# Routing chain with a scan, one fused placement, counts ahead of ranks and later gates; two small tiles placed behind the large ones

### What does this kernel compute?

```
def chunk_gmlp(h, w_in, v_gain, w_s, b_s, w_out):
    u, v = split(gelu(h @ w_in))
    sv = einsum('gts,bcsgd->bctgd', w_s * causal, rmsnorm(v, v_gain)) + b_s.T[:, :, None]
    return (u * sv) @ w_out

def hier_moe(h, ...):
    g_sel = argmax(g_logits)                  # group of a token
    p_group = softmax(g_logits)[g_sel]
    top_p, top_i = top_k(softmax(e_logits of that group), 2)
    gates = p_group * top_p / sum(top_p)
    order = argsort(expert of each of the 2048 (token, choice) pairs)
    counts = bincount(expert); padded = counts rounded up to 128
    dest = padded_start[expert] + rank of the pair within its expert
    y = (silu(xb @ w1[e]) * (xb @ w3[e])) @ w2[e]      # blocks of 128 rows
    return sum over the two choices of gates * y
```

### What does the change do?

In the routing stage: `ones` and `before` are made by GpSimd instead of VectorE; the four additions that mask the groups become one; the arithmetic on `pair` and `count` moves from the head of the chain to the place where VectorE waits for TensorE; TensorE computes the counts before the ranks and signals each; the prefix sum over 32 experts, ten instructions, becomes one scan; the placement `fe` and the selection by `one1`/`one2` take fewer and in part longer instructions; the table is written to `slots` directly. The four instructions that finish the gates move to the start of the experts' stage, with a new tile `share` (32 bytes per partition) declared behind `yo`. In the gMLP's second half the tile `bs` (32 bytes per partition) is declared behind the large tiles instead of between them. Blocks that only moved are cut.

```diff
-        bs = sb("bs", [P, GM_GROUPS])
...
+        bs = sb("bs", [P, GM_GROUPS])
...
+        steps, from_last = sb("steps", [P, NE]), sb("from_last", [P, NE])
...
-        gm, pg, se = sb("gm", [P, NT]), sb("pg", [P, NT]), sb("se", [P, NT])
-        m1, m2, r1, r2 = (sb(n, [P, NT]) for n in ("m1", "m2", "r1", "r2"))
+        gm, se = sb("gm", [P, NT]), sb("se", [P, NT])
+        m1, m2, r2 = (sb(n, [P, NT]) for n in ("m1", "m2", "r2"))
-        one1, one2 = sb("one1", [P, NT, NE]), sb("one2", [P, NT, NE])
+        chosen = sb("chosen", [P, 2, NT, NE])
+        one1, one2 = (chosen[:, c] for c in range(2))
...
-        cnt, ov, c1, c2, c3 = (sb(n, [P, NE]) for n in ("cnt", "ov", "c1", "c2", "c3"))
...
+                nc.gpsimd.memset(ones[:], 1.0).then_inc(before_ready, 1)
+                pool.wait_ge(upto_in, 16)
+                nc.gpsimd.tensor_tensor(before[:], upto[:], core.ident[:], ALU.subtract).then_inc(before_ready, 1)
                 nc.gpsimd.memset(xg[:], 0.0).then_inc(cleared, 1)
...
+                pe.wait_ge(before_ready, 2)
                 pe.wait_ge(both_ready, 1)
+                for t in range(NT):
+                    last = nc.tensor.matmul(pc[:], ones[:], both[:, t], start=t == 0, stop=t == NT - 1)
+                last.then_inc(ranked, 1)
                 for t in range(NT):
                     for i in range(t):
                         nc.tensor.matmul(pr[:, t], ones[:], both[:, i], start=i == 0, stop=False)
                     last = nc.tensor.matmul(pr[:, t], before[:], both[:, t], start=t == 0, stop=True)
-                for t in range(NT):
-                    last = nc.tensor.matmul(pc[:], ones[:], both[:, t], start=t == 0, stop=t == NT - 1)
                 last.then_inc(ranked, 1)
...
-                nc.scalar.activation(r1[:], m2[:], ACT.Exp).then_inc(exp_out, 1)
+                nc.scalar.activation(gates[:, :, 1], m2[:], ACT.Exp).then_inc(exp_out, 1)
...
-                link(v.memset(ones[:], 1.0))
-
+                link(v.tensor_tensor(lg[:], logits[:], over_tiles(bias[:], NL), ALU.add))
...
+                by_group = lambda x: x.rearrange("p t (g e) -> p t g e", g=NG)
+                link(v.tensor_tensor(by_group(el[:]), by_group(lg[:, :, NG:NL]), over[:, :, 0:NG].unsqueeze(3).to_broadcast([P, NT, NG, EPG]), ALU.add))
+                dve.wait_ge(exp_out, 1)
+                link(v.tensor_reduce(se[:], f4b[:], AX.X, ALU.add))
+                link(v.reciprocal(gates[:, :, 0], se[:]))
+
...
+                link(v.tensor_tensor(m2[:], m2[:], m1[:], ALU.subtract))
+                dve.sem_inc(exp_in, 1)
+                link(v.tensor_tensor(both[:], one1, one2, ALU.add))
+                dve.sem_inc(both_ready, 1)
+
+                v.memset(steps[:], 1.0)
+                v.tensor_scalar(from_last[:], crow[:, C_EIDX:C_EIDX + NE], -1.0, float(NE - 1), ALU.mult, ALU.add)
                 dve.wait_ge(pair_ready, 2)
                 v.tensor_copy(count[:], count_i[:])
                 link(v.tensor_scalar(part_i[:, 1], pair[:], 15, None, ALU.bitwise_and))
                 link(v.tensor_scalar(part_i[:, 0], pair[:], 4, None, ALU.logical_shift_right))
                 link(v.tensor_copy(part[:], part_i[:]))
                 link(v.tensor_scalar(part[:, 0], part[:, 0], 16.0, -float(NO_ROW), ALU.mult, ALU.add))
-                dve.wait_ge(upto_in, 16)
...
-                link(v.tensor_tensor(before[:], upto[:], core.ident[:], ALU.subtract))
-                link(v.tensor_tensor(lg[:], logits[:], over_tiles(bias[:], NL), ALU.add))
...
-                link(v.tensor_tensor(fe[:, :, 0:NG], over_tiles(crow[:, C_GDESC:C_GDESC + NG], NG), each(r2[:], NG), ALU.is_equal))
-                link(v.tensor_scalar(over[:, :, 0:NG], fe[:, :, 0:NG], -1.0, -NEG, ALU.add, ALU.mult))
-                for g in range(NG):
-                    link(v.tensor_tensor(el[:, :, g * EPG:(g + 1) * EPG], lg[:, :, NG + g * EPG:NG + (g + 1) * EPG], over[:, :, g:g + 1].to_broadcast([P, NT, EPG]), ALU.add))
-                dve.wait_ge(exp_out, 1)
-                link(v.tensor_reduce(se[:], f4b[:], AX.X, ALU.add))
-                link(v.reciprocal(pg[:], se[:]))
...
-                link(v.tensor_tensor(m2[:], m2[:], m1[:], ALU.subtract))
-                dve.sem_inc(exp_in, 1)
-                link(v.tensor_tensor(both[:], one1[:], one2[:], ALU.add))
-                dve.sem_inc(both_ready, 1)
-                dve.wait_ge(exp_out, 2)
-                link(v.tensor_scalar(r2[:], r1[:], 1.0, None, ALU.add))
-                link(v.reciprocal(r2[:], r2[:]))
-                link(v.tensor_tensor(gates[:, :, 0], r2[:], pg[:], ALU.mult))
-                link(v.tensor_tensor(gates[:, :, 1], gates[:, :, 0], r1[:], ALU.mult))
 
                 dve.wait_ge(ranked, 1)
-                link(v.tensor_copy(rank[:], pr[:]))
-                link(v.tensor_copy(cnt[:], pc[:]))
-                link(v.tensor_copy(whole_i[:], rank[:]))
+                link(v.tensor_scalar(cnt_i[:], pc[:], float(P - 1), float(P), ALU.add, ALU.max))
+                link(v.tensor_scalar(cnt_i[:], cnt_i[:], P.bit_length() - 1, None, ALU.logical_shift_right))
+                link(v.tensor_scalar(ov[:], cnt_i[:], -1.0, None, ALU.add))
+                link(v.tensor_tensor_scan(a[:], steps[:], ov[:], 0.0, ALU.mult, ALU.add))
+                link(v.tensor_tensor(c3[:], a[:], ov[:], ALU.subtract))
+                link(v.tensor_tensor(c3[:], c3[:], from_last[:], ALU.add))
+
+                dve.wait_ge(ranked, 2)
+                v.scalar_tensor_tensor(rank[:], pr[:], 64.0, over_tiles(crow[:, C_EIDX:C_EIDX + NE], NE), ALU.mult, ALU.add)
+                link(v.tensor_copy(whole_i[:], pr[:]))
                 link(v.tensor_scalar(whole_i[:], whole_i[:], P.bit_length() - 1, None, ALU.logical_shift_right))
                 link(v.tensor_copy(q[:], whole_i[:]))
-
-                link(v.tensor_scalar(cnt[:], cnt[:], float(P - 1), float(P), ALU.add, ALU.max))
-                link(v.tensor_copy(cnt_i[:], cnt[:]))
-                link(v.tensor_scalar(cnt_i[:], cnt_i[:], P.bit_length() - 1, None, ALU.logical_shift_right))
-                link(v.tensor_copy(ov[:], cnt_i[:]))
-                link(v.tensor_scalar(ov[:], ov[:], -1.0, None, ALU.add))
-
-                link(v.tensor_copy(c1[:], ov[:]))
-                a, b = c1, c2
-                for step in (1, 2, 4, 8, 16):
-                    link(v.tensor_copy(b[:, 0:step], a[:, 0:step]))
-                    link(v.tensor_tensor(b[:, step:NE], a[:, step:NE], a[:, 0:NE - step], ALU.add))
-                    a, b = b, a
-
-                link(v.tensor_tensor(c3[:], a[:], ov[:], ALU.subtract))
-                link(v.tensor_tensor(c3[:], c3[:], crow[:, C_EIDX:C_EIDX + NE], ALU.subtract))
-                link(v.tensor_scalar(c3[:], c3[:], float(NE - 1), None, ALU.add))
-                link(v.tensor_scalar(over[:], q[:], 1.0, None, ALU.min))
-                link(v.tensor_tensor(fe[:], q[:], over_tiles(c3[:], NE), ALU.add))
-                link(v.tensor_tensor(fe[:], fe[:], over[:], ALU.mult))
-                link(v.tensor_tensor(fe[:], fe[:], over_tiles(crow[:, C_EIDX:C_EIDX + NE], NE), ALU.add))
-
-                link(v.scalar_tensor_tensor(flat(rank[:]), flat(q[:]), -float(P), flat(rank[:]), ALU.mult, ALU.add))
-                link(v.scalar_tensor_tensor(flat(fe[:]), flat(rank[:]), 64.0, flat(fe[:]), ALU.mult, ALU.add))
-                for c, one in enumerate((one1, one2)):
-                    link(v.tensor_tensor(one[:], one[:], fe[:], ALU.mult))
-                    link(v.tensor_reduce(dest[:, :, c], one[:], AX.X, ALU.add))
+                v.scalar_tensor_tensor(rank[:], q[:], -(64.0 * P - 1.0), rank[:], ALU.mult, ALU.add)
+                link(v.scalar_tensor_tensor(over[:], q[:], 1.0, over_tiles(c3[:], NE), ALU.min, ALU.mult))
+                link(v.tensor_tensor(fe[:], rank[:], over[:], ALU.add))
+                link(v.tensor_tensor(chosen[:], chosen[:], fe[:].unsqueeze(1).to_broadcast([P, 2, NT, NE]), ALU.mult))
+                link(v.tensor_reduce(dest[:].rearrange("p t c -> p c t"), chosen[:], AX.X, ALU.add))
                 link(v.tensor_copy(dest_i[:], flat(dest[:])))
                 link(v.tensor_scalar(at_i[:, 0], dest_i[:], 6, None, ALU.logical_shift_right))
                 link(v.tensor_scalar(at_i[:, 1], dest_i[:], 63, None, ALU.bitwise_and))
@@ -1008,8 +993,7 @@
                 link(v.tensor_copy(more[:], more_f[0:1, :]))
                 dve.wait_ge(tabled, 1)
                 link(v.tensor_copy(table[:], ptab[:, 0]))
-                link(v.scalar_tensor_tensor(table[:], ptab[:, 1], float(NO_ROW), table[:], ALU.add, ALU.add))
-                link(v.tensor_copy(slots[:], table[:]))
+                link(v.scalar_tensor_tensor(slots[:], ptab[:, 1], float(NO_ROW), table[:], ALU.add, ALU.add))
...
+        share = sb("share", [P, NT])
...
                 nc.vector.tensor_scalar(token[:], slots[:], 1, None, ALU.logical_shift_right).then_inc(tables, 1)
+
```

(45 more changed lines are left out.)

### Where does the old version spend its time?

The page is one execution under the profiler, slowest core; times in us unless marked ns, Lnnn a source line. Parts: engine busy times, 40 slices in busy tenths (PEclk is TensorE's granted clock), DMA queues, the critical chain, the costliest instruction groups (busy, mean ns, idle before and its releaser), DMA issues. The chain is left out here.

```text
span 2911.5 us, 31392 instructions
## 1 busy us (share of the span) xinstructions
PE 2666.6 (92%) x11890; PEld 2071.2 (71%) x11890; DVE 1882.4 (65%) x2550; ACT 1538.3 (53%) x1705; POOL 180.6 (6%) x156
## 2 busy tenths in 40 slices
PE   6999979993999999988989998698958999999998
PEld 5888868882888888876855443354846888888877
DVE  4112233536898898867444888664347989998864
ACT  4212120222788878866233555454317788787864
POOL 0000000001011111100000000100001111111100
PEclk9999999996999999998999999799978999999999
DMA  3222253216999999985011000001138999999851
GB/s 143 105 80 105 77 205 102 87 58 226 361 387 386 382 379 382 375 308 217 15 42 58 1 29 0 10 1 52 53 127 303 383 380 380 384 389 388 330 211 51
DMA packets 129828, 578.86 MB, mean 199 GB/s; under 512 B 29072, under 2 KB 33296, under 8 KB 75024
## 3 DMA queue, kind: packets, MB, share of 16 engines
q1 hardware_dynamic: 108080, 534.88, 48.3%
q0 software_dynamic: 19296, 33.60, 3.1%
q10 hardware_dynamic: 2304, 8.39, 0.7%
HBM read 549.52 MB, written 63.96 MB: 211 GB/s over the span
## 5 line engine op out<-in xcount | busy, mean ns | idle before, releaser
L1438 DVE TENSOR_TENSOR exp_w_lo<-experts_raw,exp_w_hi 128x2048 fp32r<-128x2048 f32 x400 | 909.3, 2289 | 146.3 <-ACT exp_w_hi L1435 137.6
L1435 ACT CAST exp_w_hi<-experts_raw 128x2048 fp32r<-128x2048 f32 x400 | 763.5, 1913 | 188.2 <-PE exp_ph L355 93.5
L353 PE MATMUL exp_ph<-exp_w_hi,exp_xT_hi 128*128 128x512 f32 x1200 | 477.2, 398 | 10.8 <-DVE exp_xT_lo L1426 10.6
L355 PE MATMUL exp_ph<-exp_w_hi,exp_xT_lo 128*128 128x512 f32 x1200 | 470.7, 392 | 0.0
L354 PE MATMUL exp_ph<-exp_w_lo,exp_xT_hi 128*128 128x512 f32 x1200 | 469.5, 391 | 0.0
L353 PE MATMUL exp_py<-exp_w_hi,exp_small 128*128 128x512 f32 x672 | 273.0, 406 | 16.0 <-DVE exp_small L1432 8.2
L353 PEld LDWEIGHTS exp_ph<-exp_w_hi,exp_xT_hi 128*128 128x128 f32 x1200 | 227.5, 190 | 57.8 <-DVE exp_xT_lo L1426 11.8
L355 PE MATMUL exp_py<-exp_w_hi,exp_small 128*128 128x512 f32 x672 | 265.8, 396 | 0.0
L354 PE MATMUL exp_py<-exp_w_lo,exp_small 128*128 128x512 f32 x672 | 265.0, 394 | 0.0
L355 PEld LDWEIGHTS exp_ph<-exp_w_hi,exp_xT_lo 128*128 128x128 f32 x1200 | 226.5, 189 | 49.0
L354 PEld LDWEIGHTS exp_ph<-exp_w_lo,exp_xT_hi 128*128 128x128 f32 x1200 | 227.0, 189 | 45.6
(11 more groups left out here) (342 smaller groups left out, 3917.2 us busy)
## 6 DMA issues: line engine op xcount, KB each, us to landing
experts_raw<-in_moe_w SPq DMA_DIRECT2D x400, 1024.0 KB, 7.6
gm_in_chunks<-in_a_w_in SPq DMA_DIRECT2D x8, 2048.0 KB, 8.5
gmlp_rows<-gin_act_out SPq DMA_DIRECT2D x64, 256.0 KB, 2.0
gout_v<-gmlp_rows SPq DMA_DIRECT2D x16, 512.0 KB, 4.9
gout_u<-gmlp_rows SPq DMA_DIRECT2D x16, 512.0 KB, 4.0
gout_raw<-in_a_w_out SPq DMA_DIRECT2D x16, 512.0 KB, 7.9
experts_raw<-in_ple_w_gate SPq DMA_DIRECT2D x8, 1024.0 KB, 6.2
at_in_chunks<-in_b_w_in SPq DMA_DIRECT2D x4, 2048.0 KB, 9.4
```

The costliest lines, as they stand in the source:

```text
L353: nc.tensor.matmul(out, x[0], w[0], start=first, stop=False)
L355: return nc.tensor.matmul(out, x[1], w[0], start=False, stop=last)
L1435: return nc.scalar.copy(w_hi[:, slot], raw[:, source])
L1438: return nc.vector.tensor_tensor(w_lo[:, slot], raw[:, source], w_hi[:, slot].bitcast(F32), ALU.subtract)
```

### How long did it take before?

| | us |
|---|---|
| median of 3 runs (2914.58 to 2918.68) | 2915.75 |
| profiled execution, its own time | 2913.41 |
| its span | 2911.5 |
| PE busy (92% of the span) | 2666.6 |
| DVE busy (65%) | 1882.4 |
| ACT busy (53%) | 1538.3 |

### What happened to the run time?

Change in run time: -0.39%.

The changed kernel takes 2904.51 us (median of 6 runs, 2900.91 to 2905.55), the kernel before 2915.44 us beside it (median of 6, 2911.3 to 2918.68). The ratio is 0.9961, with a 95% interval of 0.995 to 0.9972: 8 to 15 us faster. The profiled execution took 2904.49 us, its span 2902.7 us.

What follows compares the result with a forecast made beforehand. The prediction took VectorE's chain of dependent small instructions to bound the kernel in routing. 17 us from two routings and 4.6 us from the gMLP, counted mostly, gave about 21 us less: 2894.5 us, range 2887 to 2902.

Steps and rivals of the forecast that it cites:

- the work at the head leaves the chain: Routing, before the biased logits: the 3.2 us head goes, its work moving to GpSimd or into VectorE's wait for TensorE.
- From the first instruction on TensorE's counts or ranks to the integer destinations: Routing, VectorE: fewer count and placement instructions take about 5.7 us instead of 10.2, so 4.5 us go.
- The loads of expert weights: Start of the experts' stage: the seven loads ahead should have landed by the earlier gather; no separate size given.
- the gates' last four instructions: Moved from routing to the experts' stage, before the first weight split, which waits anyway; no separate saving given.
- the way to the slower side: Expert matmuls: shifted operands cost 6 ns on each of 5,616, 34 us, ending near 2929 us; slower by over 0.2%: 0.03.
- the place of the gMLP biases: gMLP's second half: moving `bs` brings matmuls from 396 to 390 ns, 4.6 us over 768; stated as an assumption.
- one masking addition in place of four saves 0.6 us: Routing, masking of the groups on VectorE: one addition for four saves about 0.6 us.
- a gain in routing shifts all that follows and arrives whole: After routing: TensorE runs without gaps after its first transpose, so the routing's saving, 17 us in two layers, shifts everything following.
- 17 us forecast for the routings: Both routing stages: the shorter VectorE chain saves 8.5 us per layer, 17 us in two.

### Why was the prediction wrong?

**What held.** The main cause of the measured 10.9 us is the routing's chain of dependent VectorE instructions: from its start to `token` it fell from 34.0 to 27.0 us in each of the two layers, and in layer 0 the experts' first transpose came 5.7 us earlier, nearly all of the 5.8 us by which `token` did. Putting 7.1 us of instructions whose result nobody reads back into each chain returned the time to 2918.2 us. That the work at the head leaves the chain (3.2 us) held. From the first instruction on TensorE's counts or ranks to the integer destinations it took 5.5 us where 5.7 were forecast and 10.2 were measured before. The wait for TensorE in front of it got 0.3 us shorter, which I hadn't counted. The loads of expert weights had landed by the earlier gather, and the gates' last four instructions stayed ahead of the first weight split without holding it. That the new 32-byte tile `share` might slow the experts' matmuls, the way to the slower side, was rightly given little, but not for the reason I gave: with the tile ahead of all those operands instead of behind them the time was 2902.7 us, so its place saves nothing.

**The step that failed first: the place of the gMLP biases.** I took a matmul's 396 ns in the gMLP's second half, against 390 elsewhere, for a matter of the 32 bytes of `bs` in front of its stationary tile, and booked 4.6 us. With the biases moved it takes 397 ns, the stretch is 0.4 to 0.5 us shorter, no more than it differs between traces with the same place, and with the biases put back among the large tiles the kernel takes 2904.5 us, the same as without. What makes these matmuls follow each other at 233 to 234 ns, where those of the other stages with the same shape do at 227, stays open.

**The second: that one masking addition in place of four saves 0.6 us.** The single addition was indeed shorter, but the step in front of it rose from 0.18 to 2.18 us in one layer and to 2.20 in the other, so that the way from the biased logits to the chosen experts got 1.4 us longer. GpSimd had got two jobs from VectorE; the second waits for a DMA, so its clearing of the gather buffer, 1.81 us, slid away from the chain's head. There it had held two instructions, 1.73 and 1.60 us long, that the change took out of the head; now it held VectorE's masking step. With the clearing put first in GpSimd's queue the step took 0.25 and 0.31 us, the routings 25.1 and 25.3 us, and the kernel 2898.4 us; of the 6.1 us less than in the changed kernel 3.6 lie in the routings. The chain then gave 8.9 and 8.6 us per layer, where I had forecast 8.5. The Trainium skill has the rule on its page "SBUF — State Buffer", section "Who interferes with whom": VectorE and GpSimd share a pair of SBUF ports under an exclusive lock, which single-input instructions like tensor_scalar, cast and copy need in their fast modes, and which one with two inputs contends for only against a GpSimd instruction that reads SBUF. The traces agree as far as durations go: beside the clearing, which only writes, the tensor_scalar took 2.0 us longer, and with the clearing first two-input instructions and reductions beside it kept their 0.46 and 0.19 us. The lock itself no trace shows.

**The third: that a gain in routing shifts all that follows and arrives whole.** 13.9 us were gained in the two routings, 10.9 in the median and 8.8 in the pair of profiled spans. The interval of the median, 8 to 15 us, still holds 13.9, but of four further kernels two speak for a loss, and two leave it open. With the biases put back the routings were 14.0 us shorter, and the gain was 7 to 13 us. With the chain made longer again the two routings were together 1.6 us shorter than before, and the kernel was 0 to 6 us slower (ratio 1.001, 1.0 to 1.002). In the pair of traces 4.2 us went between the routings: VectorE waited 3.5 us at the norm of layer 1, for the load of the gain, where before it waited 1.2 us for ScalarE, and TensorE 13.3 us for the gathers of further blocks, before 11.3. All five traces with the new routing show the same sign: 2.8 to 3.6 us and 12.1 to 13.6 us, and between the routings 1.5 to 6.7 us more than before. There is only one trace of the kernel before to set against them, and why these DMAs land later wasn't tried; as the cause of the missing 3 us it is argued, not shown.

Together: 17 us forecast for the routings and 4.6 for the biases make 21.6. Less 4.2 for the biases' place, less 3.1 for a chain that gave 13.9 and not 17, less some 3 lost behind it, leaves about 11. The direction was right; the range, 2887 to 2902 us, ended too low, since it counted the uncertain term of the biases almost in full.

### What carries over to other kernels?

When work goes from VectorE to GpSimd, follow what else stands in GpSimd's queue: a job that waits for a DMA pushes the ones behind it into another stretch of VectorE's chain. Here a clearing of 1.8 us held the single-input instruction beside it until its own end, in seven of eight routings. Put such a clearing where the chain has instructions with two inputs and reductions; in this kernel the first place in GpSimd's queue was that. A difference of 6 ns between two groups of matmuls is no cause: before it is booked as a gain, it needs a run that moves that one thing.

### What was not expected of the hardware?

- One VectorE instruction on 128x32 took 2.18 us instead of 0.18 beside GpSimd's clearing. In seven of the eight routings with the clearing behind GpSimd's two new jobs it took 2.07 to 2.22 us and ended 0.03 to 0.04 us after the clearing; in the eighth it took 0.32 us. The recorded starts hardly tell the two apart: 0.23 to 0.38 us ahead of the clearing in the seven, 0.22 us in the eighth.
- Moving the experts' operands of TensorE by 32 bytes per partition changed nothing that the profile resolves: 392 to 394 ns per matmul in the groups shown, at either place.
- A scan over 32 columns took 0.22 us, hardly more than the 0.19 us of one addition of that size; it replaced ten instructions that took 2.1 us.
